# A state space mixer over chunks of four tokens, in a kernel of six layers

## The edit

Four tokens make one step of the scan. Every tile now has 128 steps, so that the four tiles of a chunk lie side by side in one row of 512 and pass through VectorE together: eight passes in place of 32. For this the input matrix is needed turned by 0 to 3 tokens (E) and the output matrix turned by 0 to 4 (O), and the outputs inside a chunk of four tokens come from lag matrices made of both. These tables are made on VectorE in the stage of the u projection. In the scan each c has 32 input matmuls (32x128 by 128 columns, every fourth token), 8 for the lags, 40 that apply the lags (32x32 by 128) and 32 of states (128x32 by 127). The turned products are added on VectorE in pairs before the state matmuls. ScalarE lays out each c's operands with the zeros between groups ("widen"), makes the tables and takes y from PSUM. The skip term is inside the lag-0 matrix. The weight ring gives three of its six slots to the tables; the GELU moves into the stage of the scan.

The diff, cut to its core; the lines of the old scan, which it removes, are in the functions above, and those that it leaves out compute the same parameters as before for both layouts of the rows (some 25 VectorE instructions of 32 columns, 22 of 512) and the first O (6 of 512):

```diff
+SSM_HELD = 3
+QC = 4
...
-            k.want_halves("ssm_in", i["ssm_w_in"][0])
+            k.want_halves("ssm_in", i["ssm_w_in"][0][:, 0:D])
+            for n in range(SSM_HELD):
+                k.want("ssm_held", None, DC, 512)
+            k.want_halves("ssm_z", i["ssm_w_in"][0][:, D:2 * D])
...
+def ssm_input(k):
+    first, held = k.first["ssm_in"], k.first["ssm_held"]
+    slots = [k.slot(held + n) for n in range(SSM_HELD)]
...
+                sp.dma_start(small[:, 0:3, :], k.ins["ssm_raw"].rearrange("p (a g) -> p a g", a=3)).then_inc(landed, 16)
+                sp.dma_start(k.A[:, 0:3, :], k.ins["ssm_raw_rows"].rearrange("p (a g) -> p a g", a=3)).then_inc(landed, 16)
+                for part in range(2):
+                    sp.dma_start(E[:, 0, part, :], k.ins["ssm_b_rows"][part]).then_inc(landed, 16)
+                    sp.dma_start(O[part][:, 0, :], k.ins["ssm_c"][part]).then_inc(landed, 16)
+                    sp.dma_start(slots[part][:, (QC + 1) * T:(QC + 3) * T], k.ins["ssm_b_t"][part]).then_inc(landed, 16)
+                for n in range(SSM_HELD):
+                    sp.sem_inc(k.weights_loaded[(held + n) % SLOTS], 16)
...
                 act.preload_act_table_set(LOG_EXP)
+                act.wait_ge(landed, 16 * 8)
+                for x in (q, rows):
+                    act.activation(x["dt"], x["dt"], ACT.Exp).then_inc(exps_done, 1)
+                take(0)
                 act.wait_ge(ready, 1)
+                act.activation(q["rho"], q["re"], ACT.Exp).then_inc(exps_done, 1)
+                act.wait_ge(ready, 2)
+                act.activation(rows["rho"], rows["re"], ACT.Exp).then_inc(exps_done, 1)
                 act.preload_act_table_set(SILU)
+                take(1)
+                for n, x in enumerate((q, rows)):
+                    act.wait_ge(ready, 3 + n)
+                    act.activation(x["s0"], x["turn"], ACT.Sin, scale=TURN).then_inc(sines_done, 1)
+                    act.activation(x["s1"], x["abs"], ACT.Sin, scale=-TURN, bias=col(k, "half_pi", 0)).then_inc(sines_done, 1)
+                for m in range(2, DC):
+                    take(m)
...
+                def turn_on(re, im, by_re, by_im, re_out, im_out, sign):
+                    tt(p0, re, by_re, mult, wait=False)
+                    tt(p1, im, by_im, mult, wait=False)
+                    tt(p2, re, by_im, mult, wait=False)
+                    tt(p3, im, by_re, mult)
+                    tt(re_out, p0, p1, sub if sign > 0 else add, wait=False)
+                    if sign > 0:
+                        tt(im_out, p2, p3, add)
+                    else:
+                        tt(im_out, p3, p2, sub)
...
+                for n in range(QC - 1):
+                    turn_on(E[:, n, 0, :], E[:, n, 1, :], rows["a_re"], rows["a_im"], E[:, n + 1, 0, :], E[:, n + 1, 1, :], 1)
+                for n in range(QC):
+                    turn_on(O[0][:, n, :], O[1][:, n, :], kr, ki, O[0][:, n + 1, :], O[1][:, n + 1, :], -1)
...
+def ssm_scan(k):
...
+            @block.gpsimd
+            def _(pool):
+                for c in range(DC):
+                    if c >= 2:
+                        pool.wait_ge(products_ready, c - 1)
+                    pool.tensor_tensor(by_tile(rho[c % 2]), by_tile(k.seg[128][:, :]),
+                                       kept["rho"][:, 4 * c:4 * c + 4].unsqueeze(2).to_broadcast([P, 4, NB]), ALU.mult).then_inc(rho_ready, 1)
+            @block.scalar
+            def _(act):
+                def widen(c):
+                    if c >= 2:
+                        act.wait_ge(z_ready, c - 1)
+                        act.wait_ge(y_ready, c - 1)
+                    for h in range(2):
+                        act.activation(E_wide[:, c % 2, :, h, :], E[:, :, :, 64 * c:64 * c + 64].rearrange("p n a t -> p (n a) t"),
+                                       ACT.Copy, scale=col(k, "ssm_row_half", h))
+                        for part in range(2):
+                            ins = act.activation(O_wide[:, c % 2, part, :, :, 16 * h:16 * h + 16],
+                                                 O[part][:, :, 64 * c:64 * c + 64].rearrange("p n (b o) -> p n b o", o=16),
+                                                 ACT.Copy, scale=col(k, "ssm_state_half", h))
+                    ins.then_inc(wide_ready, 1)
+                def turns(c):
+                    if c >= 2:
+                        act.wait_ge(products_ready, c - 1)
+                    for b in range(4):
+                        ins = act.activation(by_tile(frac[c % 2])[:, b, :], k.trow[:, 0:NB], ACT.Copy,
+                                             scale=kept["turn"][:, 4 * c + b:4 * c + b + 1])
+                    ins.then_inc(frac_ready, 1)
+                    act.wait_ge(frac_ready, c + 1)
+                    if c:
+                        act.wait_ge(angle_ready, c)
+                    act.activation(scr, frac[c % 2], ACT.Identity, bias=col(k, "round", 0)).then_inc(rounded, 1)
+                def tables(c):
+                    act.wait_ge(angle_ready, c + 1)
+                    act.activation(size[c % 2], frac[c % 2], ACT.Abs).then_inc(act_step, 1)
+                    act.wait_ge(act_step, c + 1)
+                    act.activation(sine[c % 2], frac[c % 2], ACT.Sin, scale=-TURN)
+                    act.activation(cosine[c % 2], size[c % 2], ACT.Sin, scale=-TURN, bias=col(k, "half_pi", 0)).then_inc(table_ready, 1)
+                def take(c):
+                    act.wait_ge(y_ready, c + 1)
+                    act.activation(phase(k.A[:, c, :]), k.ps[:, 4 + c % 2, :].rearrange("p (s m) -> p s m", s=QC), ACT.Copy)\
+                        .then_inc(y_read, 1)
+                widen(0)
+                turns(0)
+                tables(0)
+                widen(1)
+                turns(1)
+                tables(1)
+                for c in range(DC):
+                    take(c)
+                    if c + 2 < DC:
+                        widen(c + 2)
+                        turns(c + 2)
+                        tables(c + 2)
+                act.preload_act_table_set(GELU)
+                act.wait_ge(y_read, DC)
+                for c in range(DC):
+                    act.activation(k.A[:, c, :], k.A[:, c, :], ACT.Gelu_apprx_tanh).then_inc(act_step, 1)
+                act.wait_ge(act_step, 2 * DC)
+            @block.tensor
+            def _(pe):
+                u = lambda c, b, s_: phase(k.B[:, c, :])[32 * b:32 * b + 32, s_, :]
+                def inputs(c):
+                    pe.wait_ge(wide_ready, c + 1)
+                    if c:
+                        pe.wait_ge(z_read, c)
+                    for part in range(2):
+                        for s_ in range(QC):
+                            for b in range(4):
+                                ins = pe.matmul(k.ps[:, b, NB * part:NB * part + NB],
+                                                E_wide[32 * b:32 * b + 32, c % 2, 2 * (QC - 1 - s_) + part, :, :].rearrange("p h n -> p (h n)"),
+                                                u(c, b, s_), start=(s_ == 0), stop=(s_ == QC - 1))
+                    ins.then_inc(z_ready, 1)
+                    if c >= 2:
+                        pe.wait_ge(lag_copied, c - 1)
+                    for part in range(2):
+                        for b in range(4):
+                            ins = pe.matmul(k.ps[32 * b:32 * b + 32, 6 + c % 2, 0:32 * QC], B_t[part][:, 4 * c + b, :],
+                                            O_wide[:, c % 2, part, 0:QC, b, :], start=(part == 0), stop=(part == 1))
+                    ins.then_inc(lag_ready, 1)
+                def outputs(c):
+                    y = lambda b, r: k.ps[32 * b:32 * b + 32, 4 + c % 2, NB * r:NB * r + NB]
+                    pe.wait_ge(lag_copied, c + 1)
+                    if c >= 2:
+                        pe.wait_ge(y_read, c - 1)
+                    for r in range(QC):
+                        for s_ in range(r + 1):
+                            for b in range(4):
+                                pe.matmul(y(b, r), lag[32 * b:32 * b + 32, c % 2, r - s_, :], u(c, b, s_),
+                                          start=(r == 0), stop=False)
+                    pe.wait_ge(products_ready, c + 1)
+                    for r in range(QC):
+                        for part in range(2):
+                            for b in range(4):
+                                ins = pe.matmul(y(b, r)[:, 1:NB], O_wide[:, c % 2, part, r + 1, b, :],
+                                                by_tile(prod[2 * part])[:, b, 0:NB - 1], start=False,
+                                                stop=(r == QC - 1 and part == 1))
+                    ins.then_inc(y_ready, 1)
+                inputs(0)
+                for c in range(DC):
+                    if c + 1 < DC:
+                        inputs(c + 1)
+                    outputs(c)
+            @block.vector
+            def _(dve):
+                step = Steps(dve, dve_step)
```

(197 more changed lines are left out.)

167 lines of the change are left out of this document (9 added, 158 removed).

## The program it belongs to

```python
def s5_mixer(x, w_in, lam_re, lam_im, log_dt, b_re, b_im, c_re, c_im, d_skip, w_glu, b_glu, w_out):
    u, z = jnp.split(x @ w_in, 2, axis=-1)
    ...
    a_bar = jnp.exp(lam * dt)                              # 64 groups x 64 states, complex
    b_bar = ((a_bar - 1.0) / lam)[..., None] * b_mat
    bu = jnp.einsum("blgh,gph->blgp", ug, b_bar)           # 16 inputs of a group -> 64 states
    states = lax.associative_scan(_ssm_combine, (a_seq, bu), axis=1)[1]    # s[t] = a_bar*s[t-1] + bu[t]
    y = jnp.einsum("blgp,ghp->blgh", states, c_mat).real + d_skip * ug
    y = jax.nn.gelu(y)
    y = y * jax.nn.sigmoid(y @ w_glu + b_glu)
    return (y * jax.nn.silu(z)) @ w_out
```

## Baseline

| what | value |
|---|---|
| time, median of 3 (lowest, highest) | 4592.13 us (4590.36, 4592.3) |
| the profiled execution's own time | 4597.03 us |
| its span in the profile | 4595.0 us |
| mean granted TensorE clock | 0.884 of full |
| TensorE matmul busy | 3763.7 us (82%), 19008 instructions |
| VectorE busy | 1553.5 us (34%), 2522 instructions |
| ScalarE busy | 782.4 us (17%), 1369 instructions |
| 500 to 800 us of the span: TensorE, VectorE, ScalarE busy | 208.8, 270.7, 109.1 us |
| the same stretch: granted clock in its three parts of 100 us | 0.72, 0.79, 0.76 |

### One profiled run, no edit

One profiled execution on the slowest core, in us unless ns is written; L12 is line 12 of the kernel. 1 busy time (PEld: TensorE's weight loads), 2 busy tenths in 40 slices (PEclk: granted clock), 3 DMA queues, 4 the chain that ended last, 5 costly groups with the idle time before them and its releaser, 6 DMA issues. The chain is left out here.

```text
span 4595.0 us, 47584 instructions
## 1 busy us (share of the span) xinstructions
PE 3763.7 (82%) x19008; PEld 1890.6 (41%) x19008; DVE 1553.5 (34%) x2522; ACT 782.4 (17%) x1369; POOL 74.4 (2%) x60
## 2 busy tenths in 40 slices
PE   8998567897996888899975847999986684789996
PEld 3443111343445774343422434555542343455543
DVE  1111699213115651456133572111103358211111
ACT  0001233101013430100041111111113211111110
POOL 0000000000001110000000000000000000000000
PEclk9999677898998998999986857999997685899998
DMA  4222100021213102466100202799983020279997
GB/s 143 73 105 73 37 0 0 28 78 67 75 51 115 44 17 106 156 248 229 60 19 0 110 1 75 332 429 429 429 343 113 0 92 18 75 309 429 429 429 289
DMA packets 129306, 695.70 MB, mean 151 GB/s; under 512 B 12993, under 2 KB 18625, under 8 KB 98689
## 3 DMA queue, kind: packets, MB, share of 16 engines
q1 hardware_dynamic: 109456, 649.34, 35.2%
q10 hardware_dynamic: 17392, 35.84, 2.0%
q0 software_dynamic: 2304, 8.39, 0.5%
HBM read 652.13 MB, written 41.42 MB: 151 GB/s over the span
## 5 line engine op out<-in xcount | busy, mean ns | idle before, releaser
L185 PE MATMUL banks<-work_a,weight_ring 128*128 128x512 f32 x1280 | 564.4, 602 | 63.6 <-PEq L138 39.8
L185 PE MATMUL banks<-residual,weight_ring 128*128 128x512 f32 x1280 | 563.6, 602 | 45.0 <-PEq L138 45.0
L2481 PE MATMUL banks<-weight_ring,work_c 128*64 128x512 f32 x2240 | 493.6, 593 | 26.3 <-DMA weight_ring<-in_w 24.6
L185 PEld LDWEIGHTS banks<-work_a,weight_ring 128*128 128x128 f32 x1280 | 246.9, 194 | 380.5 <-issue 356.9
L185 PEld LDWEIGHTS banks<-residual,weight_ring 128*128 128x128 f32 x1280 | 246.3, 193 | 358.1 <-issue 358.1
L185 PE MATMUL banks<-work_b,weight_ring 128*128 128x512 f32 x768 | 334.3, 593 | 4.9 <-DVE work_b L407 3.0
L2481 PEld LDWEIGHTS banks<-weight_ring,work_c 128*64 128x64 f32 x2240 | 176.6, 137 | 335.3 <-issue 286.2
L2470 PE MATMUL banks<-tmp,work_b 128*128 128x128 f32 x2368 | 279.0, 279 | 34.4 <-DVEq L2563 34.4
L2470 PEld LDWEIGHTS banks<-tmp,work_b 128*128 128x128 f32 x2368 | 271.9, 195 | 63.1 <-DVEq L2563 34.7
L2571 DVE TENSOR_TENSOR tmp<-tmp,banks 128x512 f32<-128x512 f32 x35 | 37.9, 1082 | 726.3 <-PE banks L2481 726.3
L2496 PE MATMUL banks<-weight_ring,tmp 128*64 128x512 f32 x1120 | 248.1, 594 | 29.0 <-ACT tmp L2528 29.0
(11 more groups left out here) (516 smaller groups left out, 4046.1 us busy)
## 6 DMA issues: line engine op xcount, KB each, us to landing
weight_ring<-in_w SPq DMA_DIRECT2D x210, 2048.0 KB, 17.6
weight_ring<-in_conv_w_in SPq DMA_DIRECT2D x16, 2048.0 KB, 13.3
work_b<-in_w_ada_chunks SPq DMA_DIRECT2D x12, 2048.0 KB, 8.1
work_c<-in_w_ada_chunks SPq DMA_DIRECT2D x12, 2048.0 KB, 7.9
expert_rows<-work_c ACTq DMA_DIRECT2D x35, 512.0 KB, 10.2
weight_ring<-in_ple_gate SPq DMA_DIRECT2D x8, 2048.0 KB, 9.9
weight_ring<-in_rwkv_w_rkvz SPq DMA_DIRECT2D x8, 2048.0 KB, 8.2
rwkv_scratch<-tmp ACTq DMA_DIRECT2D x48, 256.0 KB, 2.0
```

The lines of the kernel that those rows point to most:

```text
L185: last = pe.matmul(bank, w[:, c, m:m + size], src[:, c, :], start=(c == 0), stop=(c == kc - 1))
L2481: ins = pe.matmul(k.ps[side[h], 2 + j, :], xb[:, c, side[h]], slots[j][h][:, c, :], start=(c == 0), stop=(c == DC - 1))
```

## A guess before measuring

The prediction took VectorE to pace the old scan and a 21.3 us ring of handovers to bound each new period; GELU at 654 instead of 843 gave 4592 - 189 = 4403, likeliest 4410 us, range 4382 to 4460.

## Timing with the edit

New time over old: 0.9563, so faster.

| | before | after |
|---|---|---|
| time, median (lowest, highest) | 4591.24 us (4589.73, 4592.3), 4 runs | 4389.91 us (4386.89, 4395.35), 4 runs |
| ratio to before, 95% interval | | 0.9563 (0.9546 to 0.958) |
| span of the profiled execution | 4595.0 us | 4385.1 us |
| first GELU instruction starts | 842.98 us | 636.86 us |
| VectorE busy | 1553.5 us, 2522 instructions | 1369.8 us, 2292 instructions |

The kernel is 201.3 us (4.4%) faster. Between the two profiled executions the spans differ by 209.9 us, and the GELU starts 206.1 us earlier, so nearly all of the gain lies ahead of it. The profiled execution of the kernel before, 4597.03 us, was 5.8 us slower than its median and that of the kernel after, 4386.89 us, 3.0 us faster than its own, hence 209.9 and not 201.3.

The account below looks back on a forecast made before the run.

Parts of the forecast that it names:

- VectorE sets the pace where the change acts: Old scan: the same product instruction comes back after 10.08 us, so 32 tiles take 323 us on VectorE.
- VectorE's 12 us of work: New scan, each pass: 12 instructions of about 0.6 us, 2 scans of 1.2, angles and lags on VectorE.
- a ring of handovers of 21.3 us: New scan's period: take and widen 3.8, turns 1.9, angles and lags 1.5, rotations 2.5, products 7.9, state matmuls 3, handovers 0.7.
- VectorE's sums, scans and products (7.9 us): Part of the new scan's period after the four rotations, with the 80 input and lag matmuls going beside it.
- TensorE's 80 input and lag matmuls: New scan, each period: they go beside VectorE's 7.9 us, if small matmuls at different positions overlap.
- the state matmuls (3): New scan, each period: the state matmuls on TensorE were counted as 3 us of the 21.3 us.
- small matmuls at different 32-row or 32-column positions overlap: TensorE, new scan: 64x64 by 128 each 0.064 us; without any overlap 0.273 each, about 4610 us; slower had chance 0.02.
- The setup: Tables before the scan: some 64 instructions of 512 columns, about 53 us with small ones, from near 427 to near 484.
- the predicted 189: Gain at the GELU, expected at 654 us instead of 843, taken off 4592.
- the first y: Start of the new scan: first y complete near 511 us, after a setup ending near 484.
- six periods: New scan after the first y: six periods take 128 us, then a short last one 12, ending at 651.
- its own sum (4403): Whole kernel: 4592 - 189 = 4403 us; likeliest put at 4410 because such rings are more often longer than counted.

## Afterwards

### Why the prediction was right, and where its sum was off

The prediction put the time at 4410 us, in 4382 to 4460; 4389.9 was measured. The main cause of the outcome, 201 us faster, is that VectorE, which paced the old scan with 13 instructions of 512 columns on each of 32 tiles, has eight passes in place of 32, since one instruction of 512 columns now carries four tiles of 128 steps. From the first rotation to the GELU the layer took 339.0 us before and 157.7 after, which is 181.3 of the 206.1 us by which the GELU came earlier in the profiled executions. Another 19.5 us came from making the parameters beside the u projection (34.2 us from its end to the first rotation before, 14.7 after), and 5.3 us were there already at its end; these two are read from the traces, and no run changed the place of the setup alone. That the old scan hung on VectorE is shown: with only the pair sums added to the old kernel, two instructions more on VectorE and half as many state matmuls on TensorE, it became 50 us slower (4642.2 against 4591.8), the GELU coming 41.5 us later.

- That VectorE sets the pace where the change acts was right, by that run.
- That the new scan is bound not by VectorE's 12 us of work but by a ring of handovers of 21.3 us, because the next rotation stands behind the angles of the pass after it, was right. The period was 21.66 us, and with nothing changed but the place of those angles in VectorE's program it was 15.4 us, the GELU came 41.8 us earlier and the kernel was 47 us faster (4342.9 against 4389.9).
- Which engine closes the ring was wrong, and the length of that part came out right by luck. The prediction let VectorE's sums, scans and products (7.9 us) run longer than TensorE's 80 input and lag matmuls beside them, and the state matmuls (3) close it, 10.9 us. In the trace TensorE's inputs, lags and lag products take 9.2 us and outlast VectorE's 7.5, and the state matmuls take 1.9: 11.1. The small matmuls had been priced at half: 0.064 us by 128 columns is a row's busy time for each record, and a float32 matmul is two records (the program's 320 lag products are 640 records). At 0.064 us the 80 come to 5.1 us, at twice that to 10.2. The state matmuls, put too high by 1.1 us, made up for it. So the pair sums on VectorE were free in seven passes, and undoing them, with twice the state matmuls, lengthened the period by 2.0 us to 23.65 (1.7 of it in the state matmuls) and the kernel by 9 us.
- That small matmuls at different 32-row or 32-column positions overlap was right, and they do so unequally. At a granted clock of 1.00, state matmuls at four column positions came every 0.061 us for 127 columns (32 in 1.94 us), lag products on the diagonal of 32x32 positions every 0.118 (40 in 4.72). A full matmul of 512 columns took 0.86 us at full clock (two records 0.43 apart), so a quarter of it 0.215. Hence 3.5 and 1.8 times as fast. The inputs at four row positions came every 0.125 us, but for most of that time at a granted clock of 0.50, so they can't be set against the full clock. The Trainium skill, TensorEngine Tiling (Array Packing), section Overview, states up to 4 times for one dimension of at most 32 and up to 16 for two. The trace comes near the first with columns alone (3.5) and stays far from the second (1.8, with four of the sixteen positions in use).
- The setup was the mis-sized term. It was put at 427 to 484 us, 14 us beyond the u projection; it ran from 416.85 to 464.19 and ended 0.3 us ahead of it. It began 10 us earlier, 5.3 of them because the layer itself did, the rest because the prediction put the start of the stage too late; and it took 47 us, not 57, as six instructions of 512 columns took 3.86 us and the copies and scalar ones 0.43 each. That alone makes 14 of the 17 us between the predicted 189 and the measured 206.1 at the GELU.
- The earlier arrival, 5.3 us, was not foreseen. At the barrier ahead of the layer norm that precedes the mixer, SyncE issued three weight transfers for 4.5 us in the old kernel, and the barrier waited for it; with three weight slots withheld there is nothing to issue. Withholding them in the old kernel cut TensorE's idle time there from 6.65 to 2.06 us in the trace, but the total, 4591.3 us against 4591.8, does not show it beyond its uncertainty.
- Against these 19 us, the first y came 28.8 us after the end of the u projection, where 27 had been counted from the end of the setup, and six periods took 2.2 us more; the last period took 0.8 less. The 7 us that the prediction laid on its own sum (4403) for handovers were therefore not needed.

### What to carry to other kernels

When a scan or elementwise chain is bound by the count of full-width instructions on one engine, pack several short rows into one instruction and let matrices with the powers folded in do the inner steps; measure the gain by that engine's passes, not by the matmuls saved. After such a cut look for the ring: write down who waits for whom through one period, and above all which instruction of an in-order engine stands, waiting, ahead of work that is ready; here moving one of them brought the GELU forward by 41.8 us. Count what a row counts before dividing by it: here a float32 matmul left two records in the trace, and a price for each record was half the price of a matmul. A setup of 47 us cost nothing here, since it lay beside a projection that uses another engine.

### What the runs showed of the hardware

- Halving the state matmuls of the old scan, with the rest of TensorE's work the same, lowered the clock granted in 600 to 700 us, a mean over stretches at its two levels, from 0.79 to 0.60 of full and left the four records that remained taking 3.45 us, where eight had taken 5.32. TensorE waited for VectorE either way, so it cost nothing there.
- Thirty-two float32 state matmuls (128x32 by 127 columns, four column positions) took 1.94 us at a granted clock of 1.00 and 3.62 us at 0.50, in the pass where TensorE had stood idle 2.93 us before them.
- At the barrier ahead of the layer norm TensorE stood idle 6.65 and 6.70 us in the two profiled kernels where SyncE had three transfers of 2 MB to issue there (0.37 and 4.08 us in the kernel before), and 2.06 us in the four where it had none.
